# One projection group of the next head moved ahead of the first turn of the attention probabilities, in three heads of an encoder layer

## The chip, the cores and the metric

The kernel runs on one core of a Trainium2 chip. The metric is the device time of one execution in microseconds (us).

## What is computed

One hybrid encoder layer is applied to two sequences of 256 and 1024 tokens (1280 in all), width 1024, in float32. The parts that matter here are the projections of the normalised input, a windowed attention with 16 query heads in 4 groups, and a two-way mLSTM with 4 heads:

```python
z = h @ w_in + b_in
aq, ak, av, mq, mk, mv, mo, mi, mf, gates = jnp.split(z, SPLIT_POINTS, axis=-1)
ya = windowed_gqa_attention(...)        # blocks of 128 queries, keys of the block and its two neighbours
ym = bidirectional_mlstm(mq, mk, mv, mo, mi, mf, mlstm_norm)
merged = g_att * (ya @ w_att_branch) + g_mlstm * (ym @ w_mlstm_branch)
x = x + rmsnorm(merged @ w_out, post_mix_norm)
...                                     # gated conv FFN
```

In the attention, scores of a block get a distance term, a softmax with a sink, and are multiplied with the values.

## The kernel before, in words

The kernel works head by head (HEADS = 4, one mLSTM head with its group of four attention heads). Each head has two phases: `mlstm(h)`, in which ten steps of the recurrence are mixed with the projection groups "A" of this head (gates, attention queries, keys and values), and `attend(h)`, in which the ten attention blocks of 128 queries (j = 0 to 9) are mixed with the projection groups "M" of the *next* head (mLSTM queries, keys, values and output gate). The fourth head has no next one and mixes in other work; it doesn't read the tables that the change touches.

Every matrix product is done as three products of high and low parts (lines 1909 to 1911, or 1944 to 1946), eight slices deep, so a projection group is 24 products on TensorE. The "M" groups of a head are numbered 0 to 21. Group g below 12 is a unit of 128 output features (g // 3) over a chunk of tokens (g % 3): chunk 0 has 256 columns, chunks 1 and 2 have 512. They are evicted from the accumulator by ScalarE (`evac_m`, L1054). Groups 12 to 21 are the values and output gates of token blocks 0 to 9, 512 columns each; they are evicted by VectorE (`evac_vo`, L1492 and L1493). Groups take accumulator banks 0 and 1 in turn.

The order is written out by hand, one list of instructions per engine, with semaphores between the lists. In `attend(h)` of the first three heads TensorE runs: group 1, the scores of block 0, the groups of `M_FIRST`, and then for each block j the turn (transposition, L2128) of its probabilities with the scores of block j + 1 (L2109), the groups of `M_BESIDE[j]`, and the product with the values (L2141, L2142). The blocks at the ends of a sequence (0, 1, 2 and 9) have two key blocks, the others three.

For each block the other engines do this: VectorE adds the distance term to the scores and takes the maximum (L1594, L1597), ScalarE takes the exponentials (L1269), VectorE normalises the tile `prob` (L1619); TensorE turns it; ScalarE copies the turned tile as the high part (L1277), VectorE subtracts to get the low part `prob_l` (L1668); TensorE multiplies both with the values; ScalarE and VectorE read the result (L1301, L1674).

ScalarE and VectorE read `M_FIRST` and `M_BESIDE` too. ScalarE evicts the first group of `M_FIRST` before the exponentials of block 0 and the others behind them (lines 1339 to 1346); in block j it evicts the groups below 12 of `M_BESIDE[j]` behind the exponentials of block j + 1. VectorE does this in block j, between the low part of block j and the reading of its result:

```python
vo = [g - 12 for g in M_BESIDE[j] if dense and g >= 12]
for blk in vo[:1]:
    evac_vo(blk, h, 1)
if j + 1 < NB:
    normalise(j + 1, h)
for blk in vo[1:]:
    evac_vo(blk, h, 1)
```

GpSimd splits each weight unit into its high and low part (L771, L775) as soon as the SP queue has loaded it; the load of a unit waits until the last group of the unit that had its slot is done.

Of the kernel before, what the change touches and what calls it, by code (L numbers as in the profile page):

```python
# [29 lines left out]
NB = T // P  # L30
# [62 lines left out]
    BRANCH += [(u, 2) for u in range(_q, _q + KT // 2)]  # L93
NBR = len(BRANCH)

M_FIRST = [2, 3]
M_BESIDE = [[2 * j + 4, 2 * j + 5] for j in range(NB - 2)] + [[20], [21]]

TURN_BANK = [6, 7, 5]

# [80 lines left out]
def build(nc, w, xt, cols, bvo, sink, outs):  # L181
# [313 lines left out]
    with ctx_block as block:  # L495
# [523 lines left out]
        def _(act):  # L1019
# [41 lines left out]
            def evac_m(g, h, shift=0):  # L1061

                a, b = CHUNKS[g % 3]
                u = g // 3
                dst = (mq_t if u < 2 else mk_t)[:, u % 2, a:b]
                col = (HC_MQ if u < 2 else HC_MK) + u % 2
                if g == 0:
                    act.wait_ge(a_sel, lin(lambda k: k + shift + 1, h))
                evac(lambda k: ("M", k + shift, g), h, dst, hc[:, col:col + 1],
                     1.0 if u < 2 else DH ** -0.5).then_inc(ev_act, 1)  # L1070
# [82 lines left out]
            def evac_late(n):  # L1153

                g = LATE[n]
                a, b = CHUNKS[g % 3]
                u = kinds(HEADS - 1)[g // 3]
                if n >= 3:
                    act.wait_ge(s_gd[n % 3], 16)
                evac(lambda k: ("A", k, g), HEADS - 1, gw[:, n % 3, 0:b - a], hc[:, HC_G + u:HC_G + u + 1]  # L1160
                     ).then_inc(ev_act, 1)
# [171 lines left out]
            def attend(h, dense):  # L1333
# [5 lines left out]
                if dense:  # L1339
                    evac_m(M_FIRST[0], h, 1)  # L1340
                else:
                    evac_late(2)
                exps(0, h)
                if dense:
                    for g in M_FIRST[1:]:
                        evac_m(g, h, 1)
# [4 lines left out]
                for j in range(NB):  # L1351
# [11 lines left out]
                    if not dense and j == 0:  # L1363
                        ym_hi(1)
                        evac_late(4)
                        evac_late(5)
                    for g in M_BESIDE[j]:
                        if dense and g < 12:
# [30 lines left out]
        def _(dve):  # L1399
# [252 lines left out]
            def split_query(j, h):  # L1652

                dve.wait_ge(a_qh, lin(lambda k: NB * k + j + 1, h))
                for odd in range(2):
                    rows, other = slice(HD * odd, HD * odd + HD), slice(HD - HD * odd, P - HD * odd)
                    last = V.tensor_tensor(q_st[j > 0][other, odd], aq_t[rows, :, j * P:(j + 1) * P],
                                           q_st[j > 0][rows, odd].bitcast(F32), ALU.subtract)
                last.then_inc(a_ql, 1)
# [17 lines left out]
            def attend(h, dense):  # L1677
# [10 lines left out]
                for j in range(NB):  # L1688
# [5 lines left out]
                    if j + 2 < NB:  # L1694
                        split_query(j + 2, h)
                    vo = [g - 12 for g in M_BESIDE[j] if dense and g >= 12]
                    for blk in vo[:1]:
# [197 lines left out]
        def _(pe):  # L1895
# [53 lines left out]
            def m_dense(g, h, shift=0):  # L1949
                if g < 12:  # L1950
                    unit_group("M", g // 3, g % 3, h, shift)
                else:
                    vo_group(g - 12, h, shift)
# [221 lines left out]
            def attend(h, is_dense):  # L2175
# [6 lines left out]
                if is_dense:  # L2182
                    for g in M_FIRST:
                        m_dense(g, h, 1)
# [3 lines left out]
                for j in range(NB):  # L2188
                    a_turn(j, h)
                    if is_dense:  # L2190
                        for g in M_BESIDE[j]:
                            m_dense(g, h, 1)
# [203 lines left out]
```

## Time and profile before

| what | value |
|---|---|
| median of 3 runs | 2585.45 us |
| lowest and highest run | 2583.06 and 2589.18 us |
| the profiled execution's own time | 2589.8 us |
| its span | 2588.0 us |
| TensorE busy | 2503.6 us, 97% of the span |
| VectorE, ScalarE, GpSimd busy | 1254.2, 675.6 and 1465.3 us |

The profile is of one execution. All durations in the rows are from it; times in a timeline count from the start of its span. The first three `attend` phases lie at about 318 to 469, 614 to 764 and 909 to 1060 us. A matmul's record is longer than the distance to the next one, as products are pipelined: 0.39 us long and 0.23 us apart with 512 columns, 0.28 and 0.12 with 256.

### The profile page before, as it was taken

To read this page: it belongs to the slowest core of one execution; us is meant where nothing else is said; L and a number is where in the kernel's file an instruction comes from. 1 tells how busy PE (TensorE), PEld (TensorE's weight loads), DVE (VectorE), ACT (ScalarE), POOL (GpSimd) and SP (SyncE) were. 2 spreads that over 40 slices of the span, in tenths; PEclk is the share of its full clock that TensorE was granted. 3 is DMA by queue.
4 is the path that set the end of the run, shared out by engine and by line. 5 is a ranking of instruction groups with operands and counts; after the bars stand their busy time and mean duration, and the time that the engine had idled before them with its cause. 6 is when DMAs were issued, how large, how long until landed. Compare 5 with 4: busy or idle time off the path is not lost.

```text
span 2588.0 us, 37948 instructions
## 1 busy us (share of the span) xinstructions
PE 2503.6 (97%) x14636; PEld 2287.5 (88%) x14636; DVE 1254.2 (48%) x2155; ACT 675.6 (26%) x1551; POOL 1465.3 (57%) x2014
## 2 busy tenths in 40 slices
PE   8999999999999999989999999999999999999996
PEld 5778888888888888878888899999999999999996
DVE  3613566354753557464866527687440125534102
ACT  5202443234432343235432113212110111111001
POOL 3225620455215530364334488898878869987883
PEclk9999999999999999999999999999999999999998
DMA  3122211331122211223345433324224342322321
GB/s 128 37 85 82 82 31 34 102 92 44 37 74 80 78 41 31 85 81 116 115 149 167 139 123 100 114 77 141 85 74 138 97 160 78 116 74 74 121 80 60
DMA packets 121786, 234.34 MB, mean 91 GB/s; under 512 B 10232, under 2 KB 61016, under 8 KB 121608
## 3 DMA queue, kind: packets, MB, share of 16 engines
q1 hardware_dynamic: 81672, 202.95, 24.0%
q10 hardware_dynamic: 39936, 28.98, 4.1%
q8 instruction: 116, 1.90, 0.3%
q14 instruction: 62, 0.51, 0.1%
HBM read 184.35 MB, written 47.46 MB: 90 GB/s over the span
## 4 chain that ended last, share of the span: by engine, by line
PE 84%; DVE 8%; ACT 2%; DVEq 2%; POOL 1%; issue 1%; DMA 1%; SPq 0%; POOLq 0%; ACTq 0%
PE ps L1909 21%; PE ps L1911 21%; PE ps L1910 21%; PE ps L1944 2%; PE ps L1945 2%; PE ps L1946 2%; PE ps L2109 2%; PE ps L2019 2%; PE ps L2034 2%; PE ps L2128 2%; PE ps L2011 1%; PE ps L1920 1%; DVE prob L1619 1%; DVE acc L1756 1%; PE ps L2142 1%
## 5 line engine op out<-in xcount | busy, mean ns | idle before, releaser
L771 POOL TENSOR_TENSOR unit_h<-unit_raw,colt 128x256 fp32r<-128x256 f32 x884 | 577.4, 684 | 522.4 <-DMA unit_raw<-w 522.0
L775 POOL TENSOR_TENSOR unit_l<-unit_raw,unit_h 128x256 fp32r<-128x256 f32 x884 | 707.7, 832 | 31.7 <-issue 0.4
L1909 PE MATMUL ps<-ht_h,unit_h 128*128 128x512 f32 (+1 forms) x1464 | 531.0, 363 | 7.1 <-DVE ht_l L1428 2.5
L1910 PE MATMUL ps<-ht_l,unit_h 128*128 128x512 f32 (+1 forms) x1464 | 519.5, 355 | 0.0
L1911 PE MATMUL ps<-ht_h,unit_l 128*128 128x512 f32 (+1 forms) x1464 | 519.3, 355 | 0.0
L1909 PE MATMUL ps<-h_h,unit_h 128*128 128x320 f32 (+1 forms) x1408 | 438.5, 311 | 3.6 <-DVEq L1832 3.1
L1910 PE MATMUL ps<-h_l,unit_h 128*128 128x320 f32 (+1 forms) x1408 | 437.5, 311 | 0.0
L1911 PE MATMUL ps<-h_h,unit_l 128*128 128x320 f32 (+1 forms) x1408 | 437.4, 311 | 0.0
L1909 PEld LDWEIGHTS ps<-ht_h,unit_h 128*128 128x128 f32 x1464 | 278.3, 190 | 46.6 <-issue 3.4
L1911 PEld LDWEIGHTS ps<-ht_h,unit_l 128*128 128x128 f32 x1464 | 277.6, 190 | 39.1
L1910 PEld LDWEIGHTS ps<-ht_l,unit_h 128*128 128x128 f32 x1464 | 278.4, 190 | 37.1 <-issue 0.5
L1909 PEld LDWEIGHTS ps<-h_h,unit_h 128*128 128x128 f32 x1408 | 266.3, 189 | 4.5 <-DVEq L1832 3.4
L1911 PEld LDWEIGHTS ps<-h_h,unit_l 128*128 128x128 f32 x1408 | 266.6, 189 | 0.0
L1910 PEld LDWEIGHTS ps<-h_l,unit_h 128*128 128x128 f32 x1408 | 266.0, 189 | 0.4 <-issue 0.2
L1756 DVE TENSOR_TENSOR acc<-acc,sq 128x322 f32<-128x322 f32 (+1 forms) x84 | 61.2, 729 | 342.1 <-ACT sq L891 340.3
L800 POOL TENSOR_TENSOR bw<-bw,mask 128x256 f32<-128x256 f32 x40 | 29.6, 741 | 260.4 <-DMA bw<-exponent_rows_scratch 260.4
L1910 PE MATMUL ps<-f_z,unit_h 128*128 128x320 f32 x448 | 138.4, 309 | 0.0
L1911 PE MATMUL ps<-f_z,unit_l 128*128 128x320 f32 x448 | 138.4, 309 | 0.0
L1909 PE MATMUL ps<-f_z,unit_h 128*128 128x320 f32 x448 | 138.4, 309 | 0.0
L1944 PE MATMUL ps<-unit_h,ht_h 128*128 128x512 f32 x320 | 128.4, 401 | 8.1 <-DVE o_st L1493 6.4
L824 POOL TENSOR_TENSOR wk<-mk_t,tokcol 128x256 f32<-128x256 f32 x64 | 40.6, 652 | 155.1 <-PE ps L2034 83.8
L1945 PE MATMUL ps<-unit_l,ht_h 128*128 128x512 f32 x320 | 126.3, 395 | 0.0
(238 smaller groups left out, 4282.9 us busy)
## 6 DMA issues: line engine op xcount, KB each, us to landing
unit_raw<-w SPq DMA_DIRECT2D x229, 512.0 KB, 3.6
bw<-exponent_rows_scratch ACTq DMA_DIRECT2D x40, 256.0 KB, 3.7
gate_scratch<-g_st SPq DMA_DIRECT2D x28, 256.0 KB, 3.5
xr<-xt SPq DMA_DIRECT2D x2, 2568.0 KB, 10.4
x_scratch<-x SPq DMA_DIRECT2D x2, 2568.0 KB, 11.0
zo_scratch<-o_st SPq DMA_DIRECT2D x40, 128.0 KB, 1.7
ym_scratch<-y_st ACTq DMA_DIRECT2D x40, 128.0 KB, 1.9
ya_scratch<-ya_st ACTq DMA_DIRECT2D x40, 128.0 KB, 2.4
```

The source lines that it names most:

```text
L771: nc.gpsimd.tensor_tensor(unit_h[:, slot, k:k + 2], unit_raw[:, slot, k:k + 2], one_col.unsqueeze(2).to_broadcast([P, 2, P]), ALU.mult)
L775: last = nc.gpsimd.tensor_tensor(unit_l[:, slot, k:k + 2], unit_raw[:, slot, k:k + 2], unit_h[:, slot, k:k + 2].bitcast(F32), ALU.subtract)
L1756: V.tensor_tensor(acc[st][:, a:b], acc[st][:, a:b], sq[st][:, j % slots, 0:b - a], ALU.add)
L1909: mm(out_ap, wh, hi(k + k_first), start=first and k == 0, stop=False)
L1910: mm(out_ap, wh, lo(k + k_first), start=False, stop=False)
L1911: ins = mm(out_ap, wl, hi(k + k_first), start=False, stop=last and k == kts - 1)
L1944: mm(ps[:, bank, :], ht_h[:, k, t], unit_h[:, 0:4, k], start=k == 0, stop=False)
L1945: mm(ps[:, bank, :], ht_h[:, k, t], unit_l[:, 0:4, k], start=False, stop=False)
L1946: ins = mm(ps[:, bank, :], ht_l[:, k, t], unit_h[:, 0:4, k], start=False, stop=k == KT - 1)
L2019: ins = mm(ps[:, 3 + d, 0:DH + 1], qw[:, d, dt], c_st[:, d, dt], start=False, stop=dt == 1)
L2034: ins = mm(ps[:, 5 + dt, 0:DH + 1], wk[:, d, dt * P:(dt + 1) * P], v_tok[:, chunk_of(d, i)], start=True, stop=True)
L2109: ins = mm(ps[:, 2 + lo // 512, lo % 512:lo % 512 + hi - lo], q_st[j > 0][:, r % 2, r // 2], keys[:, k0:k0 + hi - lo], start=n == 0, stop= ...
```

## The change

Two tables are edited. Group 4 moves from block 0 into `M_FIRST`, every later group moves one place forward, block 8 has group 21 and block 9 has none. The number of groups, their sizes and all other code stay as they are.

```diff
-M_FIRST = [2, 3]
-M_BESIDE = [[2 * j + 4, 2 * j + 5] for j in range(NB - 2)] + [[20], [21]]
+M_FIRST = [2, 3, 4]
+M_BESIDE = [[2 * j + 5, 2 * j + 6] for j in range(NB - 2)] + [[21], []]
```

Written out:

| block j | 0 | 1 | 2 | 3 | 4 | 5 | 6 | 7 | 8 | 9 |
|---|---|---|---|---|---|---|---|---|---|---|
| before | 4, 5 | 6, 7 | 8, 9 | 10, 11 | 12, 13 | 14, 15 | 16, 17 | 18, 19 | 20 | 21 |
| after | 5, 6 | 7, 8 | 9, 10 | 11, 12 | 13, 14 | 15, 16 | 17, 18 | 19, 20 | 21 | none |

## Rows read from the trace of the kernel before

**Rows 1.** The page: engines' busy time, and the chain that ended last by engine.

```profile
PE 2503.6 (97%) x14636; PEld 2287.5 (88%) x14636; DVE 1254.2 (48%) x2155; ACT 675.6 (26%) x1551; POOL 1465.3 (57%) x2014
...
PE 84%; DVE 8%; ACT 2%; DVEq 2%; POOL 1%; issue 1%; DMA 1%; SPq 0%; POOLq 0%; ACTq 0%
```

**Rows 2.** Waits of TensorE, whole span: us in total, times, longest.

```profile
PE ps L2128 <- DVE prob L1619: 16.3, 11, 3.3
```

**Rows 3.** Timeline of TensorE, head 0, block 0: start, us, what, idle before it.

```profile
330.50 0.28 PE L1909 MATMUL ps<-ht_h,unit_h 128*128 128x256 f32 x1
...
333.25 0.28 PE L1911 MATMUL ps<-ht_h,unit_l 128*128 128x256 f32 x1
335.88 1.09 PE L2128 MATMUL ps<-ident,prob 128*128 128x128 f32 x8 [2.35 <-DVE prob L1619]
...
350.46 0.39 PE L2141 MATMUL ps<-prob_h,v_hl_a 128*128 128x512 f32 x1
```

**Rows 4.** Timeline of TensorE, heads 1 and 2: turn and values of block 0.

```profile
632.02 1.09 PE L2128 MATMUL ps<-ident,prob 128*128 128x128 f32 x8 [2.36 <-DVE prob L1619]
...
644.98 0.39 PE L2141 MATMUL ps<-prob_h,v_hl_a 128*128 128x512 f32 x1
...
927.35 1.93 PE L2128 MATMUL ps<-ident,prob 128*128 128x128 f32 x8 [2.77 <-DVE prob L1619]
...
941.93 0.39 PE L2141 MATMUL ps<-prob_h,v_hl_a 128*128 128x512 f32 x1
```

**Rows 5.** Windows: length, busy us of five engines, granted clock, DMA share, GB/s.

```profile
336.90:340.40 3.50, 3.50 (x15) 3.21 (x14) 1.32 (x4) 1.92 (x4) 2.80 (x4) 0.51 0.00 0
632.10:635.50 3.40, 3.40 (x25) 3.17 (x26) 1.20 (x4) 1.92 (x4) 3.26 (x6) 1.00 0.02 5
927.40:930.90 3.50, 3.50 (x17) 3.50 (x18) 0.00 (x0) 1.09 (x2) 3.16 (x5) 0.51 0.00 0
1089.30:1092.70 3.40, 3.37 (x21) 2.76 (x21) 1.96 (x6) 0.69 (x2) 3.40 (x6) 1.00 0.03 10
```

**Rows 6.** Timeline of TensorE, head 0, block 9: turn, group 21, values.

```profile
461.51 1.09 PE L2128 MATMUL ps<-ident,prob 128*128 128x128 f32 x8 [0.58 <-DVE prob L1619]
462.36 0.47 PE L1944 MATMUL ps<-unit_h,ht_h 128*128 128x512 f32 x1
...
467.92 0.39 PE L2141 MATMUL ps<-prob_h,v_hl_b 128*128 128x512 f32 x1
```

**Rows 7.** Timeline of ScalarE, head 0: eviction of group 2.

```profile
330.70 0.69 ACT L1054 ACTIVATE mq_t<-ps,hc 128x512 f32<-128x512 f32 x1 [5.18 <-PE ps L1911]
```

**Rows 8.** Timeline of VectorE, head 0: block 0 normalised, block 9's low part.

```profile
333.97 1.85 DVE L1619 TENSOR_SCALAR prob<-prob,small 128x256 f32<-128x256 f32 x4
...
463.27 1.29 DVE L1668 TENSOR_TENSOR prob_l<-ps,prob_h 128x512 fp32r<-128x512 f32 x2 [1.00 <-ACT prob_h L1277]
```

**Rows 9.** Timeline of VectorE, head 0, block 4.

```profile
400.12 0.85 DVE L1657 TENSOR_TENSOR q_st<-aq_t,q_st 64x256 fp32r<-64x256 f32 x2
401.01 0.42 DVE L1492 TENSOR_TENSOR v_tok<-ps,bias_vo 128x256 f32<-128x256 f32 x1
...
402.16 1.41 DVE L1619 TENSOR_SCALAR prob<-prob,small 128x384 f32<-128x384 f32 x4
404.14 0.43 DVE L1492 TENSOR_TENSOR v_tok<-ps,bias_vo 128x256 f32<-128x256 f32 x1 [0.57 <-PE ps L1946]
```

**Rows 10.** Timeline of TensorE, head 0: values of block 4, turn of block 5.

```profile
403.94 0.39 PE L2141 MATMUL ps<-prob_h,v_hl_a 128*128 128x512 f32 x1
...
405.32 1.03 PE L2128 MATMUL ps<-ident,prob 128*128 128x128 f32 x8
```

**Rows 11.** Timeline of VectorE, head 0: block 1's distance term and normalisation.

```profile
339.08 1.66 DVE L1594 SCALAR_TENSOR_TENSOR prob<-absrel,slope,ps 128x256 f32<-128x256 f32 x4 [3.25 <-PE ps L2109]
...
345.50 1.14 DVE L1619 TENSOR_SCALAR prob<-prob,small 128x256 f32<-128x256 f32 x4
```

**Rows 12.** Timeline of TensorE, head 3: a wait of the recurrence.

```profile
1089.32 0.48 PE L2019 MATMUL ps<-c_st,qw 128*128 128x257 f32 x1 [1.36 <-POOL qw L809]
```

## The prediction

> **What bounds the kernel now.** I read the page first, for which engine sets the end: TensorE is busy for 97% of the span and makes up 84% of the chain that ended last, with VectorE next at 8% [rows 1]. So the time is TensorE's work plus the moments in which it waits, and an order of its groups can only move the second part. Then the waits of TensorE: the longest entry of the whole kernel is the turn of the attention probabilities (L2128) waiting for the vector engine's normalised tile (L1619), 16.3 us in 11 waits [rows 2]. Then the timeline of each of the first three heads around that wait. In the first head the last product of group 3 is issued at 333.25 and the turn of block 0 starts at 335.88 [rows 3]; the products there follow each other by 0.12 us, so the turn could have gone at 333.37 and is 2.5 us late. In the second and third heads the same turn sits idle 2.36 and 2.77 us [rows 4]; the idle figure counts from the modelled end of the last product, 0.16 us after the next one could have been issued, so the lateness is 2.5 and 2.9 us. Last the windows, for the granted clock behind each wait: 0.51 after the first head's and the third's, 1.00 after the second's [rows 5]. 0.51 is the lower level, 1.2 GHz. What that costs shows in the time from the start of turn 0 to the start of the values of block 0, the same work in all heads: 14.58 us (335.88 to 350.46) and 14.58 (927.35 to 941.93) with the fall, 12.96 (632.02 to 644.98) without [rows 3, 4]. A fall costs 1.6 us.
>
> **What the change removes.** Group 4 (512 columns, 24 products, 5.5 us by the equal-sized group between 462.36 and 467.92 [rows 6]) now runs before turn 0. Turn 0's tile doesn't depend on it: ScalarE evicts group 2 at 330.70, then does the exponentials, then VectorE normalises from 333.97 for 1.85 us [rows 7, 8]; group 4's eviction is queued behind all of this. So the tile is ready at about 335.85 as before, TensorE gets to it at 333.4 + 5.5 = 338.9, and the wait is gone in three heads: 2.5 + 2.5 + 2.9 = 7.9 us. With it go the two falls of the clock, 2 x 1.6 = 3.2 us. Together 11.1 us. No product is added or removed; every later group moves one place forward.
>
> **What it adds at the end of each head.** Block 9 now has no group. Its turn is issued from 461.51 and TensorE goes on at 462.36 with group 21, which lasts until the values start at 467.92 [rows 6]. In this cover ScalarE copies the turned tile and VectorE subtracts, from 463.27 for 1.29 us, so the low part is ready at 464.56 [rows 8]. Without the group the values can start at about 464.6 instead of 462.36: a wait of 2.25 us, three times, 6.75 us. What waits behind it on TensorE is the next head's first scores; their consumers on ScalarE and VectorE hang on the same values, so they keep their distances and nothing else is late. The next unit's load, which waited for group 21, goes out earlier; no TensorE wait on a unit is in these stretches, so I count this at nothing. A gain from it is excluded, since the unit's splitter is queued behind the key scaling, which hangs on the scores.
>
> **What it adds in the middle.** This is the step that is easy to miss. VectorE's list of evictions is read from the same table: in each block the first value/output group of the table is evicted *before* the next block's normalisation (L1697 ahead of L1699), the second after it. Before, blocks 4 to 7 have two such groups each, and the one evicted first is also the one that TensorE runs first, so VectorE has it in time: at block 4 it evicts at 401.01, right behind the query split of 400.12 + 0.85, and the normalisation (402.16, 1.41 us) is over at 403.57, before the values start at 403.94 [rows 9, 10]. After, block 3 has groups 11 and 12; group 12 is the only one for VectorE and the *last* one TensorE runs. VectorE is free at the equivalent of 400.97 and waits for the end of the pair. An eviction behind the last group starts 0.20 us after the values (404.14 against 403.94 [rows 9, 10]), and from its start to the end of the normalisation it took 402.16 + 1.41 - 401.01 = 2.56 us. So the tile of block 4 is ready 0.20 + 2.56 + 0.05 = 2.81 us after the values of block 3 start, while those values take 1.38 us (403.94 to 405.32). Turn 4 waits 1.43 us, three times: 4.3 us. The trace has this shape once per head already: block 8 has a single group, its eviction also stands before the normalisation, and turn 9 idles 0.58 us with a tile of 256 instead of 384 columns [rows 6]. That one stays, as block 8 still has one group.
>
> **Steps that I cost at nothing, and their cover.** Turn 1 loses cover: groups 5 and 6 (5.5 + 2.9, group 3's 256 columns taking 330.50 to 333.37 [rows 3]) in place of 4 and 5, so 8.4 us and 0.9 of values = 9.3. Its chain ran from 339.08, when the scores were there, to 345.50 + 1.14 = 346.64, so 7.6 us [rows 11]: 1.7 us of room. If VectorE's normalisation took the 1.85 us of block 0 it would still fit. Turns 2 and 3 get as much cover as they had, or more. A group's bank is freed by the eviction two groups back, which stays ahead in each engine's queue.
>
> **The clock.** The new waits may bring falls of their own. Waits of 2.5 and 2.9 us brought one in two of three cases [rows 3 to 5]; a wait with 1.36 us idle at 1089.32 brought none, the stretch behind it has 1.00 [rows 5, 12]. The tail's wait is 2.0 us of idle time (from the turn's modelled end, 462.60), 1.1 us after turn 9's own 0.58 us, so it is near to the former: two falls in three, 3.2 us; bounds 0 and 3 x 1.6 = 4.8. The 1.43 us at turn 4 is near to the latter: none; bounds 0 and 4.8.
> The Trainium skill, "TensorE: Matmul & The Clock Gate", section "HAM oscillation — how this bites in real kernels", says that a wait repeated between bursts of products can drop the clock each time. The trace agrees in two heads and not in the second. By that rule all six new waits would bring a fall, and the sum would be the slower rival below.
>
> **Sum.** Removed 7.9 + 3.2 = 11.1 us. Added 6.75 + 4.3 + 3.2 = 14.25 us. Net +3.1 us. On the profiled execution's own time: 2589.8 + 3.1 = 2592.9 (its span of 2588.0 lies 1.8 us below that time). That execution is 4.4 us above the median of the runs shown, 2585.45, and above all three of them; on the median the forecast is 2588.6 us, +0.12%. What a measurement can tell here is about 0.2%, 5.2 us; so: no difference that can be told.
>
> **Rivals.**
> - *Slower: every new wait brings a fall.* The place is the product stream behind turn 4 and the values of block 9; the price is 6 x 1.6 = 9.7 us in place of 3.2, so +9.7 us and 2595.1. It decides from four falls up (11.05 + 6.4 - 11.1 = +6.4). For it: falls follow a 2.5 us wait twice of three times, and the tail has two waits close together. Against it: 1.36 us of idle brought none, so the three at turn 4 would have to behave otherwise.
> - *The middle wait is not there.* VectorE would have to have group 12 evicted without holding the normalisation. Then the sum loses 4.3 us: -1.2 us, 2584.3; with no falls either, 6.75 - 11.1 = -4.4, 2581.1. Against it: the order of the queue is plain from the code and turn 9 shows the same shape.
> - *The removal doesn't come.* The wait at turn 0 could move with the group if ScalarE evicted group 4 ahead of the exponentials. The queue has it behind them; then the whole 14.25 - 3.2 would stand as loss, +11 us, 2596.5. I give it little.
> - *Turn 1 becomes late* by more than its 1.7 us of room; each us costs 3 over the heads. By 1 us beyond the room the sum would be +6.1, 2591.6.
>
> **How the numbers follow.** Forecast (both new waits, none to three falls; -0.05 to +4.8 us, 2585.4 to 2590.3): 0.60. Slower rival: 0.20. No middle wait: 0.12. Turn 1 late: 0.05. Removal doesn't come: 0.03. Existing waits elsewhere may gain or lose a fall of 1.6 us each as everything shifts, which spreads each case by 2 to 3 us. The range 2581.1 to 2595.1 is bounded by the waits without falls and without the middle wait, and by six falls; it leaves out the last case and the edge of the spread. Faster by over 0.2% would need less than 2580.2, below even the case of no middle wait and no falls: 0.08, by the spread. Slower by over 0.2% (above 2590.7): the slower rival, most of the last two cases and a little of the forecast's upper edge, less what of the first stays under: 0.27. Within: 0.65.
>
> **What the changed kernel's profile would show.** Right: no idle time at turn 0 in the first three heads and granted clock 1.00 behind it; an idle of about 2.0 us before the values of block 9 (L2141, waiting for prob_l); a new idle of about 1.2 us at turn 4 waiting for L1619, with VectorE's eviction of block 0 starting just as group 12 ends; turn 9 idle 0.6 as before; the product count unchanged. Wrong: idle at turn 1, no idle at turn 4, or more than three falls of the clock in the three heads.

## The result, and the profile after

The changed kernel takes 2600.37 us (median of 6 runs, 2597.49 to 2602.37) against 2587.31 us for the kernel before in the same comparison: ratio 1.0049, 95% interval 1.0037 to 1.0061. It is slower by half a per cent. The forecast was 2588.6 us with a range up to 2595.1: the result lies outside it, on the side of the slower rival and beyond it. In the profiled executions the span went from 2588.0 to 2600.6 us, so the question is where 12.6 us went, where the forecast had 3.1.

The page of the changed kernel comes first. It has the same number of products and TensorE is about as busy as before in us (2503.6 before), so the new time is for the most part waiting.

```profile
span 2600.6 us, 37948 instructions
...
PE 2505.3 (96%) x14636; PEld 2288.4 (88%) x14636; DVE 1257.8 (48%) x2155; ACT 674.1 (26%) x1551; POOL 1462.7 (56%) x2014
```

TensorE's waits in the changed kernel (us in total, times, longest). The wait of the turn has grown from 16.3 [rows 2] to 20.2 us, although the three waits that the change was to remove are gone, and the values now wait too.

```profile
PE ps L2128 <- DVE prob L1619: 20.2, 11, 3.3
...
PE ps L2141 <- DVE prob_l L1668: 6.0, 3, 2.0
```

TensorE in the first head's `attend` phase, changed kernel, by time: turn 0; values of block 2 and turn 3; values of block 3 and turn 4; turn and values of block 9.

```profile
337.35 0.39 PE L1911 MATMUL ps<-ht_h,unit_l 128*128 128x512 f32 x1
337.57 1.03 PE L2128 MATMUL ps<-ident,prob 128*128 128x128 f32 x8
...
373.50 0.39 PE L2141 MATMUL ps<-prob_h,v_hl_a 128*128 128x512 f32 x1
...
375.62 1.09 PE L2128 MATMUL ps<-ident,prob 128*128 128x128 f32 x8 [1.04 <-DVE prob L1619]
...
390.66 0.39 PE L2142 MATMUL ps<-prob_l,v_hl_a 128*128 128x512 f32 x1
393.98 1.97 PE L2128 MATMUL ps<-ident,prob 128*128 128x128 f32 x8 [2.93 <-DVE prob L1619]
...
466.97 1.09 PE L2128 MATMUL ps<-ident,prob 128*128 128x128 f32 x8 [0.57 <-DVE prob L1619]
470.07 0.50 PE L2141 MATMUL ps<-prob_h,v_hl_b 128*128 128x512 f32 x1 [2.01 <-DVE prob_l L1668]
```

Turn 0 follows the last product by 0.22 us, where it was 2.5 us late [rows 3]. Block 9's values start 3.10 us after their turn; TensorE was free for other work 0.85 us after it [rows 6], which leaves the 2.25 us of the forecast. But turn 4 is 393.98 - 390.66 - 0.23 = 3.1 us late instead of 1.4 (2.9 in the other two heads), and turn 3, for which nothing was forecast, is 1.2 to 1.3 us late where it was 0.3.

Four windows of the changed kernel follow: behind turn 4 of the first head, behind the values of block 9 (the tail) of the first head, around those of the second head, and behind turn 4 of the second head. Each has its length, the busy us of PE, PEld, DVE, ACT and POOL, the granted clock, the DMA share and GB/s.

```profile
394.00:397.40 3.40, 3.40 (x16) 3.40 (x17) 0.52 (x1) 0.00 (x0) 0.00 (x0) 0.53 0.02 5
470.50:473.90 3.40, 3.40 (x29) 3.23 (x28) 0.00 (x0) 0.00 (x0) 0.00 (x0) 1.00 0.95 357
768.90:772.30 3.40, 2.59 (x8) 2.10 (x9) 0.76 (x2) 0.00 (x0) 0.00 (x0) 0.55 0.96 378
694.00:697.10 3.10, 3.10 (x17) 3.10 (x16) 0.07 (x1) 0.00 (x0) 0.00 (x0) 0.53 0.00 0
```

The clock falls to its lower level of 1.2 GHz behind turn 4 in each of the three heads; the time from turn 4 to its values is 15.42, 15.47 and 15.51 us where it was 13.82 in all three. Behind the tail it fell in the second head only.

Next come VectorE and GpSimd beside turn 4's tile. This is VectorE of the changed kernel in the first head, from the eviction of group 12:

```profile
389.72 0.42 DVE L1492 TENSOR_TENSOR v_tok<-ps,bias_vo 128x256 f32<-128x256 f32 x1 [3.40 <-PE ps L1946]
...
390.39 0.74 DVE L1614 TENSOR_TENSOR small<-small 128x4 f32<-128x4 f32 x1
391.20 0.18 DVE L1616 RECIPROCAL small<-small 128x4 f32<-128x4 f32 x1
391.45 2.47 DVE L1619 TENSOR_SCALAR prob<-prob,small 128x384 f32<-128x384 f32 x4
```

This is GpSimd in the stretch of turn 3 and in that of turn 4:

```profile
365.44 2.33 POOL L771 TENSOR_TENSOR unit_h<-unit_raw,colt 128x256 fp32r<-128x256 f32 x4 [11.11 <-DMA unit_raw<-w]
367.92 2.82 POOL L775 TENSOR_TENSOR unit_l<-unit_raw,unit_h 128x256 fp32r<-128x256 f32 x4
387.90 2.33 POOL L771 TENSOR_TENSOR unit_h<-unit_raw,colt 128x256 fp32r<-128x256 f32 x4 [17.17 <-DMA unit_raw<-w]
390.37 3.01 POOL L775 TENSOR_TENSOR unit_l<-unit_raw,unit_h 128x256 fp32r<-128x256 f32 x4
```

These are the same two splits in the kernel before:

```profile
374.52 2.48 POOL L771 TENSOR_TENSOR unit_h<-unit_raw,colt 128x256 fp32r<-128x256 f32 x4 [15.04 <-DMA unit_raw<-w]
...
392.49 2.33 POOL L771 TENSOR_TENSOR unit_h<-unit_raw,colt 128x256 fp32r<-128x256 f32 x4 [12.52 <-DMA unit_raw<-w]
```

The shape is the one forecast: VectorE waits for group 12 (3.40 us idle), evicts it, and only then normalises. The size is not the one forecast. The four normalisations take 2.47 us where the row used for the estimate has 1.41 [rows 9], and in the second and third heads they take 2.88. GpSimd is splitting a weight unit beside them (387.90 to 393.4). Its load waits for group 11, which now ends as the *first* group of block 3 and not as the last. In the kernel before the same split started at 392.49, when the tile of block 4 was already turned (390.12). And unit 7, whose load waits for group 8, is now split from 365.44 to 370.7, beside the maximum of block 3. There two small VectorE operations ahead of the exponentials take 0.60 and 0.62 us in place of 0.16 and 0.17, which is as much as turn 3's new lateness:

```profile
369.45 0.60 DVE L1602 SCALAR_TENSOR_TENSOR small<-sinks,small 128x4 f32<-128x4 f32 x1
370.13 0.62 DVE L1605 TENSOR_SCALAR small<-small 128x4 f32<-128x4 f32 x1
```

Whether it is the split that stretches them, the experiments are to tell.

### The profile page after: what moved, and what is told of

It is laid out like the page before. It is cut to its first block, busy times and chain, and to the rows that moved or that the text cites. A ratio compares the mean times of both kernels' runs of the same rounds, so it can differ in the third digit from the quotient of the medians.

```text
span 2600.6 us, 37948 instructions
## 1 busy us (share of the span) xinstructions
PE 2505.3 (96%) x14636; PEld 2288.4 (88%) x14636; DVE 1257.8 (48%) x2155; ACT 674.1 (26%) x1551; POOL 1462.7 (56%) x2014
## 4 chain that ended last, share of the span: by engine, by line
PE 84%; DVE 9%; ACT 2%; DVEq 2%; POOL 1%; issue 1%; DMA 1%; SPq 0%; POOLq 0%; ACTq 0%
PE ps L1909 21%; PE ps L1911 21%; PE ps L1910 21%; PE ps L2109 2%; PE ps L1944 2%; PE ps L1946 2%; PE ps L1945 2%; PE ps L2019 2%; PE ps L2034 2%; PE ps L2128 2%; PE ps L2011 1%; DVE prob L1619 1%; PE ps L1920 1%; DVE acc L1756 1%; DVE x L1765 1%
## 5 line engine op out<-in xcount | busy, mean ns | idle before, releaser
L1946 PE MATMUL ps<-unit_h,ht_l 128*128 128x512 f32 x320 | 125.7, 393 | 0.0
```

What stands on the lines that cost most here:

```text
L1946: ins = mm(ps[:, bank, :], ht_l[:, k, t], unit_h[:, 0:4, k], start=False, stop=k == KT - 1)
```

## The experiments

All ratios are against the kernel before, run on the same chip in the same comparison, with the 95% interval in brackets. "Late" is the start of a turn less the last issue of the values ahead of it, less 0.23 us, from the profile of each run.

**1. The middle: block 3's eviction behind the normalisation** (of the changed kernel).

```diff
-                    for blk in vo[:1]:
+                    first = int(bool(vo) and M_BESIDE[j][0] >= 12)
+                    for blk in vo[:first]:
                         evac_vo(blk, h, 1)
...
-                    for blk in vo[1:]:
+                    for blk in vo[first:]:
```

> The changed kernel, but where a block has only one value/output group and it is the last group TensorE runs (group 12 in block 3, group 21 in block 8), VectorE evicts it behind the next block's normalisation instead of ahead. Theory (the eviction's place in VectorE's queue makes turn 4 late): the 2.9 to 3.1 us of lateness at turn 4 (from the end of values 3, less 0.23) go in all three heads, with them the three falls of the clock behind them (3 x 1.6), and turn 9 loses its 0.75 to 1.2 us too; about -16 us against the changed kernel, 2584. Rival (only GpSimd's splitting slows VectorE, the place doesn't matter): turn 4 stays over 1.5 us late, and the kernel stays above 2592.

2590.86 us, ratio 1.0004 (0.9995 to 1.0013), which can't be told from the kernel before. It is 0.45% less than the changed kernel's ratio, some 12 us. TensorE in the first head, the last product of the values of block 3 and turn 4:

```profile
390.01 0.39 PE L2143 MATMUL ps<-prob_l,v_hl_a 128*128 128x512 f32 x1
390.24 1.03 PE L2129 MATMUL ps<-ident,prob 128*128 128x128 f32 x8
```

Turn 4 is on time in all three heads, and no fall lies behind it. The edit, as written, leaves block 8's single group ahead (its first entry, 21, is also above 12), so that part of the expectation was not tried here. Without it the parts removed come to 8.9 + 4.9 = 13.8 us. The clock now falls behind the tail in three heads of three, where the changed kernel's profile had one fall, and at some 1.5 us each that takes back about 3: 11 us, near to what came. Turn 3 stays 1.1 to 1.4 us late. So the eviction's place is a necessary part of turn 4's wait. In this run the normalisation starts at 386.19 and takes 1.41 us, and the split starts at 387.20: without the eviction ahead of it, the normalisation is nearly done before the split could stretch it.

**2. The front alone** (of the kernel before).

```diff
-M_FIRST = [2, 3]
-M_BESIDE = [[2 * j + 4, 2 * j + 5] for j in range(NB - 2)] + [[20], [21]]
+M_FIRST = [2, 3, 4]
+M_BESIDE = [[5]] + [[2 * j + 4, 2 * j + 5] for j in range(1, NB - 2)] + [[20], [21]]
```

> The kernel before, with group 4 moved ahead of turn 0 and nothing else: block 0 has group 5 alone, blocks 1 to 9 are as before. Theory (the front part of the change is worth what the forecast said): the waits at turn 0 go (7.9 us) with their falls (0 to 3.2 us); turn 1 has 5.5 + 0.9 us of cover against a chain of 7.6 us and becomes 1.2 us late in each head; net -4 to -7.5 us, about 2581. Rival (the loads and splits that shift with it bring waits of their own): no faster than before, with new lateness at turns 2 to 4.

2582.48 us, ratio 0.9974 (0.9964 to 0.9984). Turn 0 is on time and no falls lie behind it; turn 1 pays with 1.5 to 1.8 us. TensorE in the first head: turn 0, the values of block 0, turn 1.

```profile
338.04 1.03 PE L2128 MATMUL ps<-ident,prob 128*128 128x128 f32 x8
...
345.50 0.39 PE L2141 MATMUL ps<-prob_h,v_hl_a 128*128 128x512 f32 x1
...
347.88 1.09 PE L2128 MATMUL ps<-ident,prob 128*128 128x128 f32 x8 [1.29 <-DVE prob L1619]
```

The gain of the front part is real and of the size forecast: 7.9 + 3.2 us for the waits and their falls, less 4.7 us at turn 1, is 6.4 us, and 6.5 were measured.

**3. The tail alone** (of the kernel before).

```diff
-M_BESIDE = [...] + [[20], [21]]
+M_BESIDE = [...] + [[20, 21], []]
```

> The kernel before, with group 21 moved from block 9 to block 8 and nothing else. Theory: the values of block 9 start 3.10 us after turn 9 instead of 6.41, so 2.25 us of wait per head (6.75), turn 9 is no longer late (-0.75 to -1.2 us per head, -2.7), falls behind the tail 0 to 3 (0 to 4.8 us): +4 to +9 us, about 2592. Rival (the earlier loads of the next head's units shorten the recurrence): +1 us or less.

2593.89 us, ratio 1.0020 (1.0008 to 1.0031), within the expected band. TensorE in the first head: turn and values of block 9.

```profile
464.15 1.04 PE L2128 MATMUL ps<-ident,prob 128*128 128x128 f32 x8
467.20 0.68 PE L2141 MATMUL ps<-prob_h,v_hl_b 128*128 128x512 f32 x1 [2.01 <-DVE prob_l L1668]
```

The time from turn to values is 3.05 us in all heads, turn 9 itself is no longer late, and falls lie behind the tail in two heads.

**4. GpSimd's two splits held** until block 3, respectively block 4, is normalised (in the changed kernel; the eviction order is left as it is).

```diff
+                if h:
+                    pool.wait_ge(a_p, NB * (h - 1) + 5)
                 take(lambda k: a_unit(k, 0), h)
...
                 for u in range(M_UNITS):
+                    if u == M_UNITS - 1:
+                        pool.wait_ge(a_p, NB * h + 4)
                     take(lambda k, u=u: m_unit(k + 1, u), h)
```

> The changed kernel, but GpSimd may split unit 7 of the next head only after block 3 is normalised, and the first gate unit only after block 4 is normalised; the eviction order is left as it is. Theory (GpSimd's splitting beside VectorE's chain is what made the middle wait larger than forecast): turn 4's lateness falls from 2.9 to 3.1 us to 1.4 us, turn 3's from 1.2 to 0.3 us, and the three falls behind turn 4 go; -7.3 to -12 us against the changed kernel, 2588 to 2593. Rival (the eviction order alone made it 3 us): turn 4's lateness stays near 3 us and the time within 3 us of the changed kernel.

2594.38 us, ratio 1.0018 (1.0009 to 1.0027): 0.31% less than the changed kernel's ratio, some 8 us. VectorE in the first head; the eviction is where it was, the operations have their old lengths:

```profile
388.03 0.42 DVE L1496 TENSOR_TENSOR v_tok<-ps,bias_vo 128x256 f32<-128x256 f32 x1 [3.40 <-PE ps L1950]
...
388.70 0.15 DVE L1618 TENSOR_TENSOR small<-small 128x4 f32<-128x4 f32 x1
388.93 0.18 DVE L1620 RECIPROCAL small<-small 128x4 f32<-128x4 f32 x1
389.18 1.41 DVE L1623 TENSOR_SCALAR prob<-prob,small 128x384 f32<-128x384 f32 x4
```

and TensorE: turn 3 without idle time, turn 4 with less than half of what it had.

```profile
373.94 1.09 PE L2132 MATMUL ps<-ident,prob 128*128 128x128 f32 x8
...
390.65 1.09 PE L2132 MATMUL ps<-ident,prob 128*128 128x128 f32 x8 [1.28 <-DVE prob L1623]
```

Turn 4 is 1.44 us late in all three heads, where the forecast had worked out 1.43, turn 3 is back at 0.3, and behind a wait of 1.28 us idle the clock doesn't fall in any head. So turn 4's 2.9 to 3.1 us are two things: 1.4 us from the order of VectorE's queue, and 1.5 to 1.6 us from GpSimd's split. Behind the longer wait the clock fell in all three heads, and behind the shorter one in none. The two parts don't add up freely: with the eviction behind (experiment 1) the split costs turn 4 nothing. The parts removed here come to 12.2 us (4.6 at turn 4, 4.9 of falls, 2.7 at turn 3); the saving is smaller because the clock falls behind the tail in three heads here, in the first for twice as long. From the values of block 9 to the first product with `c_st` it is 23.79 us there, and 20.97 in the changed kernel's first head, which has no fall. Over the three heads the added falls take back some 4 us.

**5. Both middle remedies** (experiment 1, and the split of unit 7 held as in 4).

> The changed kernel with block 3's eviction of group 12 behind the normalisation of block 4, and GpSimd's split of unit 7 held until block 3 is normalised. Theory (turn 3's extra lateness is the split of unit 7 beside VectorE, and is apart from turn 4's): turn 3's time from the end of values 2 falls from 1.4 to 0.55, turn 4's is 0.23, the tail stays at 3.10 with its falls; 2.7 us less than with the eviction moved alone (2590.9, ratio 1.0004), about 2588, within 0.1% of the kernel before: the tail and what the front gives then cancel. Rival (the hold makes group 12 wait for its unit): no gain against the eviction moved alone, and a wait of TensorE on the split in block 3.

2585.84 us, ratio 0.9991 (0.9980 to 1.0002). Turns 3 and 4 are as in the kernel before in all heads (0.53 and 0.23 us from the last issue of the values). What is left of the change is the front's gain and the tail's loss, with falls behind the tail in three heads, two of them twice as long as the others. Their sum by the profile is a loss of some 3 us (11.1 gained, 6.75 and some 7 lost). The measured time shows none, and the difference isn't accounted for.

**6. The split moved on purpose, in the kernel before.** Tables and evictions as before; only the start of the first gate unit's split is held, until the maximum of block 6.

```diff
+                if h:
+                    pool.wait_ge(a_m, NB * (h - 1) + 7)
                 take(lambda k: a_unit(k, 0), h)
```

> The kernel before with its own tables and evictions, but GpSimd may split the first gate unit only once the maximum of block 6 is there, so that the split runs beside the normalisation of block 6 in the second and third heads' predecessors (three splits in all). Theory (GpSimd's splitting slows VectorE's operations beside it): the four normalisations of block 6, 1.41 us together in the kernel before, take 2.2 to 2.9 us in each head; turn 6 had 1.7 us of room, so it becomes 0 to 0.8 us late; time within 3 us of the kernel before. Rival (the slow operations in the changed kernel have another cause, as the eviction right ahead of them): they keep 1.41 us.

2588.56 us, ratio 1.0000 (0.9989 to 1.0011). The size expected missed: the four normalisations took 1.55 us. The split came too early, 410.71 to 416.2, and the normalisations began only at 415.86. What did lie in it was stretched: the query split ahead of them took 1.75 us where it has 0.85 [rows 9]. So it was held 2.6 us longer, until the exponentials of block 6 (`a_x` in place of `a_m`):

> The kernel before with its own tables and evictions, with the split of the first gate unit held until the exponentials of block 6 are done, 2.6 us later than in the run that held it until the maximum. Theory (GpSimd's split slows the vector operations beside it that read and write the main memory): the split begins within 0.2 us of the start of the eviction ahead of the normalisation of block 6, so all four normalisations lie in it and take 2.2 to 2.9 us in place of 1.41, in all three heads; turn 6, with 1.7 us of room, becomes 0 to 0.8 us late. Rival (they are slow in the changed kernel for what stands ahead of them in VectorE's queue): 1.41 us.

2587.92 us, ratio 0.9999 (0.9990 to 1.0009). VectorE in the first head, block 6:

```profile
413.77 0.42 DVE L1494 TENSOR_TENSOR v_tok<-ps,bias_vo 128x256 f32<-128x256 f32 x1
...
414.45 0.53 DVE L1616 TENSOR_TENSOR small<-small 128x4 f32<-128x4 f32 x1
415.05 0.18 DVE L1618 RECIPROCAL small<-small 128x4 f32<-128x4 f32 x1
415.31 2.82 DVE L1621 TENSOR_SCALAR prob<-prob,small 128x384 f32<-128x384 f32 x4
```

and GpSimd:

```profile
413.77 2.45 POOL L771 TENSOR_TENSOR unit_h<-unit_raw,colt 128x256 fp32r<-128x256 f32 x4 [36.04 <-ACT small L1273]
416.36 3.04 POOL L775 TENSOR_TENSOR unit_l<-unit_raw,unit_h 128x256 fp32r<-128x256 f32 x4
```

The normalisations take 2.82 us in each of the three heads, with no table changed and VectorE's queue as before. The split is the only thing moved, so it makes the slowing. It cost nothing here, as turn 6 has 1.7 us of room: it was 0.0 to 0.2 us late.

**7. Block 8's eviction behind the normalisation** (of the kernel before): is turn 9 late for the reason that the forecast gave?

```diff
-                    for blk in vo[:1]:
+                    first = int(len(vo) == 2)
+                    for blk in vo[:first]:
```

> The kernel before with its own tables, but in block 8 VectorE evicts group 20 behind the normalisation of block 9 instead of ahead. Forecast's view (turn 9 is late for the place of this eviction, as turn 4 is in the changed kernel): turn 9's time from the end of values 8 falls from 0.98 to 1.45 to 0.23 us, -2.5 to -3 us. Rival (turn 9 is late since its exponentials end only 0.2 us before the eviction does): 0.1 to 0.3 us per head, no difference that can be measured.

2585.92 us, ratio 0.9992 (0.9981 to 1.0003), no difference that can be told. Turn 9 starts 0.81 to 0.83 us from the last issue of the values in place of 0.98, 1.45 and 0.99: the rival is right for the larger part. VectorE still waits 0.45 us for the exponentials behind the low part of block 8. In two heads the gain is 0.15 to 0.18 us. The second head's 0.62 is for the most part something else. In the kernel before, GpSimd's masking of `bw`, which is no split, lies there beside the normalisations:

```profile
754.74 1.61 DVE L1619 TENSOR_SCALAR prob<-prob,small 128x256 f32<-128x256 f32 x4
755.46 0.73 POOL L800 TENSOR_TENSOR bw<-bw,mask 128x256 f32<-128x256 f32 x1 [63.05 <-DMA bw<-exponent_rows_scratch]
```

They take 1.61 us, and 1.14 in the other two heads and in all three of this run, where they are all but over when the masking begins (753.41 + 1.14 against 754.35 in the second head).

**8. ScalarE's exponentials first** (of the kernel before, tables unchanged).

```diff
                 if dense:
-                    evac_m(M_FIRST[0], h, 1)
+                    pass
                 else:
                     evac_late(2)
                 exps(0, h)
                 if dense:
-                    for g in M_FIRST[1:]:
+                    for g in M_FIRST:
                         evac_m(g, h, 1)
```

> The kernel before with its own tables, but ScalarE evicts group 2 behind the exponentials of block 0 instead of ahead. Theory (turn 0's tile is late because the exponentials, whose input is there at about 329.1, wait for group 2 to end at 330.5): the exponentials start 1.5 to 2.2 us earlier, turn 0's idle time falls from 2.4 to 2.8 us to 0.3 to 0.9 us, and the falls of the clock behind it go; -4.5 to -8.5 us, about 2582. Rival (the exponentials wait for VectorE as much as for the eviction, or the eviction of group 2 is then what holds a group): under 2 us gained.

2577.20 us, ratio 0.9952 (0.9935 to 0.9969), more than expected. ScalarE in the first head starts the exponentials at 327.22, as soon as the small operations behind the maximum are done, where it had waited for group 2. VectorE then normalises and TensorE turns without a wait:

```profile
329.92 1.14 DVE L1619 TENSOR_SCALAR prob<-prob,small 128x256 f32<-128x256 f32 x4
```

```profile
331.54 1.04 PE L2128 MATMUL ps<-ident,prob 128*128 128x128 f32 x8
```

The four normalisations take 1.14 us in place of 1.85 [rows 8]: they are now over before the split that used to lie beside them begins (332.59). In the kernel before it began at 334.37, beside normalisations that ran from 333.97 to 335.82:

```profile
334.37 2.50 POOL L771 TENSOR_TENSOR unit_h<-unit_raw,colt 128x256 fp32r<-128x256 f32 x4 [9.47 <-DMA unit_raw<-w]
```

Those 0.7 us explain why no idle time is left, where 0.3 to 0.9 us were expected.

**9. The two together** (7 and 8), the fastest version.

> The kernel before with its own tables, with group 2's eviction behind the exponentials of block 0 and group 20's behind the normalisation of block 9. Theory (the two are apart): turn 0 without idle time as in the run with the first edit alone (2577.2, ratio 0.9952), turn 9 at 0.83 us after the values of block 8 in place of 0.99 to 1.47; another 0.5 to 1.1 us, ratio 0.994 to 0.996. Rival (one gives back what the other gained): ratio above 0.997.

2573.18 us, ratio 0.9948 (0.9935 to 0.9962). It beats both kernels, but the intervals don't tell it from experiment 8 alone. Turn 9 starts 0.82 us from the last issue of the values in each head.

## Why the prediction was wrong

The parts, by the steps of the forecast, as the profiles measured them over the three heads:

| step | forecast us | measured us |
|---|---|---|
| wait at turn 0 removed | -7.9 | -7.9 |
| two falls of the clock behind it removed | -3.2 | -3.2 |
| wait ahead of the values of block 9 | +6.75 | +6.75 |
| falls behind that wait | +3.2 (two) | +1.4 (one) |
| wait at turn 4 | +4.3 | +8.9 |
| falls behind turn 4 | 0 | +4.9 (three) |
| turn 3 | 0 | +2.7 |
| sum | +3.1 | +13.6 |

The measured sum is 1.0 us above the difference of the spans (12.6). One fall of the clock outside these phases, at 122 to 125 us of the kernel before (granted 0.50 there, 1.00 in the changed kernel), is worth about -1.6 us of it; the rest isn't taken apart.

- **What bounds the kernel, and the front.** Right. Experiment 2 shows the removal by itself, at the price worked out. One thing was in the prediction's own rows and went unread: the normalisations of block 0 took 1.85 us and those of block 1, of the same size, 1.14 [rows 8, 11]. The first lay beside a split.
- **The tail.** Right in the wait: 2.25 us in each head (experiment 3). The number of falls there differs between the profiles: one head in the changed kernel, two or three in the other kernels with this tail.
- **The middle.** The mechanism was right (experiment 1: with the eviction behind, turn 4 is on time), and the 1.43 us came out as 1.44 when the split was held (experiment 4). The term was mis-sized: 4.3 us over the three heads, where 8.9 were measured. The failed step is "from its start to the end of the normalisation it took 402.16 + 1.41 - 401.01 = 2.56 us". These durations come from a stretch of the kernel before in which GpSimd was idle. In the changed kernel the stretch has GpSimd's split in it, and the same chain takes 4.0 to 4.2 us.
- **What was costed at nothing.** The prediction looks at loads in one place only, at the end of a head: the next unit's load "goes out earlier; no TensorE wait on a unit is in these stretches, so I count this at nothing". It asked only whether TensorE waits for a unit, and it didn't put the question for the groups in the middle. The load of a unit hangs on a group. A group that ends earlier starts a load earlier, and 3.7 to 3.8 us after that group's end a split of 5.3 us on GpSimd, which slows a part of VectorE's operations. It fell on turn 4's tile (1.5 to 1.6 us per head) and on turn 3's (0.9 to 1.0 us per head, 2.7 in all). Experiment 4 shows both, experiment 5 shows turn 3's, and experiment 6 shows the slowing by itself. "Turns 2 and 3 get as much cover as they had, or more" was true of the cover and missed the chain.
- **The clock.** "The 1.43 us at turn 4 is near to the latter: none" was right for 1.43 us (experiment 4, no fall in three heads), but the wait was 2.8 to 2.9 us idle, and behind it the clock fell in all three heads, at 4.9 us. Four falls came, one more than the prediction's own bound for its forecast. The slower rival had six at +9.7 us; with four it gives +6.4, and the result is past both because the rival too had the waits at their forecast length. Nor does every fall cost 1.6 us: those that last twice as long cost 2.8 to 3.0 (experiments 4, 5 and 6).
  The prediction names the Trainium skill, "TensorE: Matmul & The Clock Gate", section "HAM oscillation — how this bites in real kernels", for a fall behind each new wait. That came at turn 4 in three heads of three and at the tail in one of three; the waits in the page's example are longer than those here.
- **Turn 9.** The forecast took it for the same shape as turn 4. Experiment 7 shows that only 0.15 to 0.18 us of its 0.75 is the eviction's place. Its lateness was also read from the first head alone; in the second it was 1.22 us, by a GpSimd operation beside the normalisations, the very thing that the middle term left out.

Of the other rivals none came: the middle wait was there, turn 1 is on time in all heads of the changed kernel, and the front's gain didn't stay away.

The clock's falls are the part that stays open: which of two equal waits is followed by one isn't settled here. Counted over the profiles, waits of 2.0 us idle ahead of the values of block 9 were followed by a fall in 12 heads of 15, and waits of 2.3 us and more at turn 0 in 11 of 15. Waits of 1.3 us at turn 4 (experiment 4) and of 1.3 to 1.6 us at turn 1 (experiment 2) were followed by a fall in none of 3 each.

## What to carry to other kernels

When a group of work moves, list everything that its *end* releases, down to other engines: here a load, and through it a 5 us job on GpSimd. Then ask what that job will lie beside, not only who waits for it. Where two rows of one operation and size differ in length, ask why before either is used. A duration read from a profile holds only with the neighbours that it had there; before it goes into a sum, look at what the other engines do in the new place. And where a tile is late, look first for a queue entry that stands ahead of it for no reason: moving one eviction behind the exponentials gave 0.5% where moving 5.5 us of cover gave back less than it took.

## What the runs showed of the hardware

Some of VectorE's operations are slowed by GpSimd's element-wise ones, and others are not. Beside a split, four scalings of 128x384 that read and write the main on-chip memory took 2.47 to 2.88 us in place of 1.41, two subtractions with both inputs there 1.75 in place of 0.85, and tiny ones of 128x4 0.53 to 0.74 in place of 0.15 to 0.17. Those that read the accumulator memory kept their length beside the same splits: the distance term took 2.19 us and the low part 1.88 with or without one, the evictions 0.42 and 0.41. So did the maximum, which reads the main memory (1.75 us with or without).

GpSimd gave way less, with four operations in 3.01 to 3.13 us in place of 2.82, but not always. Beside subtractions of VectorE with two inputs in that memory, a long one first, they took 4.26 in the kernel before:

```profile
319.98 1.87 DVE L1681 TENSOR_TENSOR kk_l<-kk_t,kk_h 128x1280 fp32r<-128x1280 f32 x1
320.64 4.26 POOL L775 TENSOR_TENSOR unit_l<-unit_raw,unit_h 128x256 fp32r<-128x256 f32 x4
```

The Trainium skill, "SBUF — State Buffer", section "SBUF: two separate sides", says that VectorE and GpSimd share one pair of memory ports as an exclusive lock held for a whole instruction, and that VectorE needs it in a two-port mode or with two inputs in that memory. The runs agree as far as they show it. The stretched subtractions have two inputs in that memory, and the evictions, the distance term, the low part and the maximum have one. A tiny operation was held by 0.4 to 0.6 us, no more than one of GpSimd's four instructions lasts (0.6 to 0.7 us), and GpSimd was held by 1.4 us beside subtractions of 1.87 and 1.73. That the scalings run in a two-port mode is inferred from their rate, an estimate from rows: from 256 to 384 columns one of them grows by (1.41 - 1.14) / 4 = 0.07 us, a distance term by (2.19 - 1.66) / 4 = 0.13.
